# Up projection of a feed-forward layer: seven half-depth products instead of eight for two token blocks

### Which function is being tuned?

```python
def reference(...):
    ...
    x = x + rmsnorm(mixed, post_mix_norm)
    h2 = rmsnorm(x, pre_ffn_norm)                                   # tokens x 1024
    gu = h2 @ w_up                                                  # 1024 x 5632: gate half, up half
    f = (silu(gu[..., :D_FF]) * gu[..., D_FF:]) @ w_down            # 2816 x 1024
    x = x + rmsnorm(f, post_ffn_norm)
    return x, ...
```

### What does the change do?

For 20 of the 22 hidden tiles the up projection of token blocks 1 and 2 is made by Strassen's method on a 2 by 2 by 2 cut: the depth of 1024 in two halves of 512, the weight columns of gate and of up as the two outputs, and the two token blocks as the two columns. Seven products of half depth take the place of eight. Block 0 is multiplied as before, with the same weight halves.

GpSimd forms four sums and differences of weight halves for each tile and splits eight operands of 512 columns in place of two of 1024 (the first two in one go). VectorE and ScalarE form, once, the differences of the token blocks (`sT`, and `t4` in the place of part of `mH`). These lie where `x1` was; `x1` is written to memory when it is done and read back before the tail. The products' sums go on in PSUM banks and partly through ScalarE copies and VectorE additions.

```diff
--- before.py
+++ after.py
...
-FF_USES = 4 + KD
+FF_USES = KD
...
+PAIRS = FT - 2
+STEPS, OPS = 11, 8
+COPIED = 2 * SG * (NT + 1)
+FREE_STEP = (2, 4, 5, 6, 7, 8, 10, 11)
+W_OP = C_FF + 5
...
+        sT = at("sT", [P, KD, T], F32R, off=H0)
+        wsum = [at("wsum0", [P, 512], off=T0 + (6 * TH[0][1] + T) * 4), at("wsum1", [P, 512], off=TRI0)]
...
+        def chain_b(s):
+            return A[3 + s % 2][:, 0:BW]
+        bank_a, bank_c, bank_d, bank_e = G[1][:, 0:BW], G[0][:, 0:BW], G[2][:, 0:TH[0][1]], A[2][:, 0:TH[0][1]]
+        def diffs(k, x):
+            i = 2 * x
+            return [sT[:, k + 4 * (q // 3), q % 3 * BW:(q % 3 + 1) * BW] for q in (i, i + 1)]
+        def pair_op(s):
+            return OPS * s + 4 * (s // 2)
+        def down_op(k):
+            return 20 * k + 16 if k < FT // 2 - 1 else OPS * PAIRS + 4 * (FT // 2 - 1)
+        def half(o):
+            h = (2 * ((C_FF + 4) % SPL) + o) % (2 * SPL)
+            part = slice(512 * (h % 2), 512 * (h % 2) + 512)
+            return wH[h // 2][:, part], wL[h // 2][:, part]
+        def wait_freed(eng, o):
+            q = o - 2 * SPL
+            if q < 0:
+                chunk_, c = 4 + q // 2, 1 if q >= -2 else 2
+                eng.wait_ge(g_ready[c], U_FF + chunk_ + 1)
+                return
+            k = min(max(q - 16, -1) // 20, FT // 2 - 1)
+            for kd in (k, k + 1, FT // 2 - 1):
+                if 0 <= kd < FT // 2 and 0 <= q - down_op(kd) < 4:
+                    eng.wait_ge(g_ready[2], U_FF + 4 + KD * kd + 4 * ((q - down_op(kd)) // 2) + 4)
+                    return
+            s = next(s for s in range(PAIRS) if 0 <= q - pair_op(s) < OPS)
+            eng.wait_ge(op_done, STEPS * s + FREE_STEP[q - pair_op(s)])
...
+                    for c in range(3):
+                        sp.wait_ge(x1_done, KD * (c + 1))
+                        sp.dma_start(cols3(x1_scr, c), cols3(x1, c)).then_inc(xt_in, 16)
...
+                    for s in range(PAIRS):
+                        f, t = 4 + 2 * s + 2 * (s // 2), s + 2
+                        for h, o in enumerate((0, FF)):
+                            if s == 0:
+                                sp.wait_ge(w_split, C_FF + 2 + h + 2)
+                            elif s % 2 == 0:
+                                sp.wait_ge(w_split, W_OP + down_op(s // 2 - 1) + 2 * h + 2)
+                            elif h == 0:
+                                sp.wait_ge(w_sum, 4 * s)
+                            else:
+                                sp.wait_ge(w_split, W_OP + pair_op(s - 1) + 7)
+                            load_ff(f + h, wup[:, :, ds(o + t * P, P)], KD, P)
+                        if s % 2:
+                            load_downs(s // 2)
+                    load_downs(FT // 2 - 1)
...
-                sp.wait_ge(g_ready[c], U_LAST - KD)
+            sp.wait_ge(op_done, STEPS * PAIRS)
+            sp.dma_start(x1[:, :, :], x1_scr).then_inc(xt_in, 16)
...
-            ends = (1, 2, 3, 4, 8, 12, 13, 14, 15, 16, 20, 24)
-            for i in range(5):
-                for t in range(12):
-                    kt, w = (2, 512) if t % 6 >= 4 else (KD, P)
-                    u = ends[t - 3] if t >= 3 else t - 2
-                    split(i * 12 + (C_FF + 4 + t), i * 24 + (U_FF + 4 + u), kt, w, C_FF + 4 + t)
...
+            def operand(o, src, n=1):
+                for x in range(n):
+                    wait_freed(pool, o + x)
+                hi, lo = half(o)
+                if n == 2:
+                    h = (2 * ((C_FF + 4) % SPL) + o) % (2 * SPL)
+                    hi, lo = wH[h // 2][:, :], wL[h // 2][:, :]
+                pool.tensor_copy(hi, src).then_inc(w_hi, n)
+                pool.wait_ge(w_hi, C_FF + 4 + o + n)
+                pool.tensor_tensor(lo, src, hi.bitcast(F32), ALU.subtract).then_inc(w_split, n)
+            def pair_operands(s):
+                f, o = 4 + 2 * s + 2 * (s // 2), pair_op(s)
+                a = raw(f)
+                operand(o, a[:, :], 2)
+                b = raw(f + 1)
+                if s:
+                    pool.wait_ge(w_split, W_OP + pair_op(s - 1) + 8)
+                pool.tensor_tensor(wsum[0][:, :], b[:, 0:512], b[:, 512:1024], ALU.add).then_inc(w_sum, 1)
+                pool.wait_ge(w_sum, 4 * s + 1)
+                pool.tensor_tensor(wsum[1][:, :], wsum[0][:, :], a[:, 0:512], ALU.subtract).then_inc(w_sum, 1)
+                pool.wait_ge(w_sum, 4 * s + 2)
+                operand(o + 2, wsum[1][:, :])
+                operand(o + 3, wsum[0][:, :])
+                pool.wait_ge(w_split, W_OP + o + 4)
+                pool.tensor_tensor(wsum[0][:, :], a[:, 0:512], b[:, 0:512], ALU.subtract).then_inc(w_sum, 1)
+                pool.tensor_tensor(wsum[1][:, :], wsum[1][:, :], a[:, 512:1024], ALU.subtract).then_inc(w_sum, 1)
+                pool.wait_ge(w_sum, 4 * s + 4)
+                operand(o + 4, wsum[0][:, :])
+                operand(o + 5, b[:, 0:512])
+                operand(o + 6, b[:, 512:1024])
+                operand(o + 7, wsum[1][:, :])
+            def down_operands(k):
+                f = 6 * k + 8 if k < FT // 2 - 1 else 64
+                for t in range(2):
+                    operand(down_op(k) + 2 * t, raw(f + t)[:, :], 2)
+            for k in range(FT // 2 - 1):
+                pair_operands(2 * k)
+                pair_operands(2 * k + 1)
+                down_operands(k)
+            down_operands(FT // 2 - 1)
...
+            def diff_high(kk):
+                if kk == 0:
+                    act.wait_ge(xt_in, 64)
+                act.wait_ge(x1_mul, 24 + 4 * kk + 4)
+                for x in range(3):
+                    act.copy(diffs(kk, x)[0], tmpT[kk][x][:, :]).then_inc(hH_ready, 1)
...
+            def hidden_pair(s):
+                i, par = s % 2, (s // 2 + 1) % 2
+                act.wait_ge(uL_ready, s + 3)
+                act.wait_ge(op_done, STEPS * s + 1)
+                act.copy(cols(sq[i], 1), chain_b(s)).then_inc(a_copied, 1)
+                act.wait_ge(formed, 9 * s + 2)
+                act.activation(cols(sq[i], 1), cols(sq[i], 1), ACT.Silu).then_inc(gate_silu, 1)
+                act.wait_ge(formed, 9 * s + 3)
+                act.activation(cols(sq[i], 0), cols(sq[i], 0), ACT.Silu).then_inc(gate_silu, 1)
+                act.wait_ge(op_done, STEPS * s + 5)
+                act.copy(cols(sq[i], 2), chain_b(s)).then_inc(a_copied, 1)
+                act.wait_ge(op_done, STEPS * s + 7)
+                act.copy(u3s[par][i][:, :], chain_b(s)).then_inc(a_copied, 1)
+                act.wait_ge(formed, 9 * s + 8)
+                act.activation(cols(sq[i], 2), cols(sq[i], 2), ACT.Silu).then_inc(gate_silu, 1)
+                act.wait_ge(formed, 9 * s + 9)
+                act.copy(uH[par][:, i, :], sq[i][:, :]).then_inc(uH_ready, 1)
...
+            def differences(kk):
+                def scaled_by(out, row, c, other, op):
+                    dve.scalar_tensor_tensor(out=out[:, :], in0=cols(x1[:, row, :], c), scalar=nrm[:, 16 + row:17 + row], in1=other[:, :],
+                                             op0=ALU.mult, op1=op).then_inc(x1_mul, 1)
+                t1, t2, t3, t4 = tmpT[kk]
+                dve.wait_ge(hH_ready, 72 + kk + 1)
+                if kk >= 2:
+                    dve.wait_ge(hL_ready, 72 + 3 * (kk - 1))
+                scaled_by(t1, kk, 1, x12[kk % 2], ALU.subtract)
+                scaled_by(t3, kk + 4, 2, x12[kk % 2], ALU.subtract)
+                dve.wait_ge(x1_mul, 24 + 4 * kk + 1)
+                scaled_by(t2, kk + 4, 2, t1, ALU.add)
+                dve.wait_ge(x1_mul, 24 + 4 * kk + 3)
+                scaled_by(t4, kk + 4, 1, t2, ALU.subtract)
+            def diff_low(kk):
+                for x in range(3):
+                    hi, lo = diffs(kk, x)
+                    dve.wait_ge(hH_ready, 76 + 3 * kk + x + 1)
+                    dve.tensor_tensor(lo, tmpT[kk][x][:, :], hi.bitcast(F32), ALU.subtract).then_inc(hL_ready, 1)
...
+            def hidden_pair(s, between=()):
+                i, par = s % 2, (s // 2 + 1) % 2
+                u3, gates1, gates2, gates0 = u3s[par][i][:, :], cols(sq[i], 1), cols(sq[i], 2), cols(sq[i], 0)
+                dve.wait_ge(op_done, STEPS * s + 3)
+                dve.wait_ge(a_copied, COPIED + 3 * s + 1)
+                dve.tensor_tensor(gates1, gates1, bank_a, ALU.add).then_inc(formed, 1)
+                dve.wait_ge(formed, 9 * s + 1)
+                dve.tensor_tensor(gates1, gates1, cols(rsF, 1), ALU.mult).then_inc(formed, 1)
+                dve.wait_ge(op_done, STEPS * s + 4)
+                dve.tensor_tensor(gates0, bank_d, cols(rsF, 0), ALU.mult).then_inc(formed, 1)
+                dve.wait_ge(op_done, STEPS * s + 7)
+                dve.wait_ge(a_copied, COPIED + 3 * s + 3)
+                dve.tensor_tensor(u3, u3, bank_c, ALU.subtract).then_inc(formed, 1)
+                dve.wait_ge(op_done, STEPS * s + 9)
+                dve.wait_ge(gate_silu, 6 + 3 * s + 1)
```

(259 more changed lines are left out.)

4 lines of the change are left out of this document (3 added, 1 removed).

### What did one profiled run look like?

The page is one execution under the profiler, slowest core; times in us unless marked ns, Lnnn a source line. Parts: engine busy times, 40 slices in busy tenths (PEclk is TensorE's granted clock), DMA queues, the critical chain, the costliest instruction groups (busy, mean ns, idle before and its releaser), DMA issues.

```text
span 2827.8 us, 44530 instructions
## 1 busy us (share of the span) xinstructions
PE 2746.3 (97%) x18529; PEld 2622.2 (93%) x18529; DVE 1349.8 (48%) x2462; ACT 848.9 (30%) x1964; POOL 794.8 (28%) x505
## 2 busy tenths in 40 slices
PE   7999999999999999999999998999999999999997
PEld 6988997998899899999999987799999999999997
DVE  6587468648747842222323234386633333333334
ACT  5454255145326503323233332333300000000004
POOL 2332324323333332212222121132222323231322
PEclk9999999999999999999999999999999999999999
DMA  6534444434344431122232389961111101110111
GB/s 210 179 107 127 160 128 154 131 122 139 92 166 127 147 105 51 42 66 82 53 93 53 84 232 261 289 238 62 45 45 34 57 31 60 31 60 30 54 49 69
DMA packets 340257, 301.54 MB, mean 107 GB/s; under 512 B 25609, under 2 KB 308793, under 8 KB 338721
## 3 DMA queue, kind: packets, MB, share of 16 engines
q1 hardware_dynamic: 255760, 242.30, 28.0%
q10 hardware_dynamic: 84296, 56.40, 6.7%
HBM read 249.49 MB, written 102.91 MB: 125 GB/s over the span
## 4 chain that ended last, share of the span: by engine, by line
PE 58%; DMA 2%; SPq 2%; DVE 2%; POOL 1%; ACT 1%; issue 1%; DVEq 0%; POOLq 0%
PE ps L2160 16%; PE ps L2161 16%; PE ps L2162 16%; PE ps L2452 2%; PE ps L2481 2%; DMA kraw<-in_cache_kv_w_dram 1%; PE ps L2498 1%; PE ps L2544 1%; SPq L601 1%; DMA wraw<-in_w_out_dram 1%; PE ps L2767 1%; PE ps L2467 0%; SPq L662 0%; PE ps L2168 0%; SPq L577 0%
## 5 line engine op out<-in xcount | busy, mean ns | idle before, releaser
L2160 PE MATMUL ps<-hH,wH 128*128 128x384 f32 (+1 forms) x1896 | 631.9, 333 | 2.2 <-ACT zs L968 2.2
L2162 PE MATMUL ps<-hH,wL 128*128 128x384 f32 (+1 forms) x1896 | 618.6, 326 | 0.0
L794 POOL CAST wH<-wraw 128x1024 fp32r<-128x1024 f32 (+2 forms) x186 | 202.4, 1088 | 1480.3 <-issue 776.3
L2161 PE MATMUL ps<-hL,wH 128*128 128x384 f32 (+1 forms) x1896 | 618.4, 326 | 0.0
L796 POOL TENSOR_TENSOR wL<-wraw,wH 128x1024 fp32r<-128x1024 f32 (+2 forms) x186 | 446.8, 2402 | 14.9
L2160 PE MATMUL ps<-mH,wH 128*128 128x384 f32 (+1 forms) x1128 | 371.0, 329 | 0.0
L2160 PEld LDWEIGHTS ps<-hH,wH 128*128 128x128 f32 x1896 | 356.5, 188 | 15.5 <-issue 13.5
L2161 PE MATMUL ps<-mL,wH 128*128 128x384 f32 (+1 forms) x1128 | 370.7, 329 | 0.0
L2162 PE MATMUL ps<-mH,wL 128*128 128x384 f32 (+1 forms) x1128 | 370.1, 328 | 0.0
L2161 PEld LDWEIGHTS ps<-hL,wH 128*128 128x128 f32 x1896 | 356.9, 188 | 0.0
L2162 PEld LDWEIGHTS ps<-hH,wL 128*128 128x128 f32 x1896 | 356.0, 188 | 0.0
(11 more groups left out here) (385 smaller groups left out, 5037.7 us busy)
## 6 DMA issues: line engine op xcount, KB each, us to landing
wraw<-in_w_in_dram SPq DMA_DIRECT2D x92, 512.0 KB, 3.9
wraw<-in_w_up_dram SPq DMA_DIRECT2D x44, 512.0 KB, 3.7
ssdcr<-cum_scr ACTq DMA_DIRECT2D x32, 512.0 KB, 4.8
out_dram<-in_cache_kv_w_dram SPq DMA_DIRECT2D x16, 960.0 KB, 6.6
wraw<-in_w_down_dram SPq DMA_DIRECT2D x22, 512.0 KB, 3.6
kraw<-in_cache_kv_w_dram SPq DMA_DIRECT2D x40, 256.0 KB, 8.6
vraw<-in_cache_kv_w_dram SPq DMA_DIRECT2D x40, 256.0 KB
ssds<-in_state_ssm_dram ACTq DMA_DIRECT2D x16, 512.0 KB, 4.2
```

The costliest lines, as they stand in the source:

```text
L794: pool.tensor_copy(hi, a).then_inc(w_hi, 1)
L2160: pe.matmul(dst, hi, cols(mH[:, k, :], c), start=k == 0, stop=False)
L2161: pe.matmul(dst, hi, cols(mL[:, k, :], c), start=False, stop=False)
L2162: last = pe.matmul(dst, lo, cols(mH[:, k, :], c), start=False, stop=k == kt - 1)
```

### What were the times without the change?

| what | value |
|---|---|
| median of 3 runs | 2823.44 us (2817.82 to 2829.01) |
| span of the profiled execution (a run of its own) | 2827.8 us |
| TensorE busy, whole span | 2746.3 us, 97% |
| VectorE, ScalarE, GpSimd busy, whole span | 48%, 30%, 28% |
| stretch 2100 to 2400 us (feed-forward rounds): TensorE busy | 300.00 of 300.00 us, granted clock 1.00 |
| same stretch: VectorE, ScalarE, GpSimd busy | 104.18, 20.98, 85.82 us |
| same stretch: share of the DMA engines | 0.15 |
| issue of the first down weights of a round, twice, two rounds apart | 2123.76 and 2267.07 us |

### What was expected?

TensorE was taken to bound the feed-forward rounds; the time of the kernel before, less 38.7 us for the removed matmuls, with 3 us of that gain taken off for the two ends, gave 2788 us, range 2779 to 2806 us.

### Did it help?

Faster: a run takes 1.0% less time than it did.

The changed kernel takes 2793.87 us (median of 4 runs, 2791.63 to 2797.63), the kernel before in the same session 2825.84 us. The ratio is 0.9896, with a 95% interval of 0.9877 to 0.9916: 32.0 us less.

A forecast was written before the change was run, and what follows sets the result against it.

The forecast's parts named there:

- The main cause: Feed-forward rounds: 240 fewer TensorE matmuls (20 x 12 x 0.161) save 38.7 us, a round going from 71.7 to 67.8 us.
- GpSimd keeps up: Rounds: GpSimd, given the most new work, needs 44 of 67.8 us a round, so no wait was expected.
- The prediction's rival: Rounds: 512-column GpSimd operations cost nearly 1024-column ones, 74.4 us a round, kernel about 2850 us; slower by over 0.5%: 0.07.
- The residual rows cost nothing: Before the tail: reading residual rows back takes 13.7 us and fits under the last-but-one down product of 24 us.
- The two ends: Way into the feed-forward rounds and tail: 3 us in all taken off the gain.
- the work of VectorE there: Way in: VectorE forms the differences in some 26 us, while TensorE has about 31 us of other products.
- a loss on the way in: Entry to the rounds, where VectorE must form the differences: up to 4 us may be lost.

### Why was the prediction right, and where it was off?

The prediction was 2788 us, in a range of 2779 to 2806 us; the kernel took 2793.87 us.

**The main cause, right.** The kernel got 32 us faster because TensorE has 240 matmuls fewer and TensorE alone sets the length of a round: it was busy for all 71.65 us of a round before and for all 67.73 us after. The prediction counted 20 tiles x 12 matmuls x 0.161 us = 38.7 us (the product is 38.6); the rounds went from 71.65 to 67.72 us, 39.4 us for ten, or 0.164 us for each matmul. With 12 matmuls whose sums nothing reads added to each tile, and the rest of the change kept, a round took 71.61 us and the kernel 2832 us, so the count is all there is to the gain of the rounds.

**GpSimd keeps up, right.** The prediction gave it 44 us of work in a round of 67.8 us, on the assumption that half the columns cost half the time; it is 48.7 us, since a two-input operation on 512 columns takes 1.30 to 1.44 us and one on 1024 columns 2.42 us. The prediction's rival, half-wide operations at nearly full price and so 74.4 us of GpSimd work in a round, did not come about.

**The residual rows cost nothing, right.** Reading them back took 14.6 us, against 13.7 us forecast, under a down product of 24 us, and TensorE waited for them nowhere.

**The two ends, the mis-sized term.** The prediction took off 3 us for the way in and the tail together; the way in alone cost 8.9 us, and the tail was 1.1 us shorter in the trace, so the two ends cost 4.8 us more than was taken off. That is most of the 6 us between 2788 and 2794 us; another 2.4 us is the kernel before, which took 2825.84 us beside the change and 2823.44 us in the runs that the prediction started from, and the rounds gained 0.7 us more than counted. Two things were missed on the way in.

First, the work of VectorE there was put at 26 us, an estimate for which the prediction shows no rows. From the first difference to the last VectorE was busy for 32.1 us, in a stretch of 37.1 us. In a run that held GpSimd back until VectorE had made the differences, it was busy for 24.7 us in a stretch of 31.7 us, so the estimate is near what VectorE needs when GpSimd forms hardly any weights beside it. The difference is GpSimd, which formed weights at the same time: two differences took 1.07 us while GpSimd was idle and 4.07 us beside it, and with GpSimd held back six low parts took 2.69 us instead of 7.83. Only operations that read both inputs from SBUF were seen to be hit. In the rounds of the changed kernel, a multiplication with one input in PSUM stayed at 0.52 us, though it started while a GpSimd operation ran in all 18 tiles looked at; of two with both inputs in SBUF, the one that ran into GpSimd's operations took 1.24 us on average and ended 0.38 us behind the GpSimd operation each time, and the one that mostly started while GpSimd was idle, or at the end of an operation, 0.54 us. The Trainium skill, "SBUF — State Buffer", section "Who interferes with whom", says that a VectorE instruction with two SBUF inputs contends with a GpSimd instruction that reads SBUF, and not with one that only writes it. The trace agrees: the pair that took 4.07 us beside GpSimd's split and sum took 1.07 us beside its memset, which only writes.

Second, the prediction counted a loss on the way in only where the differences come late. They came 0.6 us late. What came later was a plain copy on ScalarE that frees the PSUM bank of the next product, queued behind an activation that waited for VectorE: 5.2 us of wait. Behind it TensorE ran at half its clock for 6.2 us (granted clock 0.50), which cost 2.8 us more. With four of VectorE's low parts moved behind the first tile's first gate operations, VectorE was as slow as before, but the wait was 0.4 us, the clock did not fall, and the feed-forward stretch shrank by 7.4 us, to a kernel of 2786 us. That nearly reaches what the matmul count alone allows: 766.7 - 39.4 = 727.3 us for the stretch, against 728.75 us.

### What carries over to other kernels?

Where one engine is busy throughout and nothing makes it wait, count what leaves its queue; the gain is that count times the distance of two starts, if the engines that do the extra work stay well under the new length of a round. Look for the loss at the seam, where the new stage begins: there several engines do one-time work in a fixed order, and a short operation behind a waiting one can stop the main engine. When pricing VectorE work beside busy GpSimd, take the price of operations with two SBUF inputs from rows where GpSimd was reading SBUF too.

### What did the runs show of the hardware?

- GpSimd's slowing of VectorE depends on what both read. While GpSimd cleared `m2` (a memset, 7.4 us), two differences took 1.07 us on VectorE, as beside an idle GpSimd; beside GpSimd's split and sum, which read SBUF, such a pair took 4.07 us. VectorE operations with one input in PSUM took 0.52 us beside such GpSimd operations too.
- In these rows the engine that started second was the slow one. VectorE's slow operations started while a GpSimd operation ran and ended 0.38 us behind it; in the run with GpSimd held back, one of GpSimd's sums started 0.23 us behind a VectorE operation and took 3.95 us instead of 1.43 us, while VectorE's next four, one right behind the other, kept their 0.52 us.
- A wait of 5.2 us cost TensorE 2.8 us more: the granted clock fell to 0.50 and came back 6.2 us after the restart. In the run with GpSimd held back, a wait of 2.8 us was also followed by matmuls 0.29 us apart; waits of 0.4 and 0.6 us were not.
